# Chunk loop of a gated linear-attention mixer: queries without zero padding, one score product per head on its own 64 partitions

## What was changed

Queries are kept in one copy, without zeros. Each score product now names 64 partitions of keys and queries, one per head, so a level has 16 matmuls of 64 moving columns where it had 8 of 128. The two heads of a pair write to two PSUM banks (a bank now holds one head of each of the four pairs), and the score tile is indexed to match. The query operations of VectorE and ScalarE run over 128 partitions and half as many elements per partition at the middle levels, and once instead of twice at the first and last.

```diff
--- before.py
+++ after.py
@@ -1116,9 +1116,8 @@
         s_bwd = [sb(f"b_s{i}", W) for i in range(2)]
 
 
-        BY_HEAD = [P, 2, CT, P]
-        first = [sb(f"{n}_first", BY_HEAD if n[0] == "q" else W) for n in ("qf", "kf", "qb", "kb")]
-        mid = [[sb(f"{n}_mid{i}", BY_HEAD if n[0] == "q" else W) for i in range(2)] for n in ("qf", "kf", "qb", "kb")]
+        first = [sb(f"{n}_first", W) for n in ("qf", "kf", "qb", "kb")]
+        mid = [[sb(f"{n}_mid{i}", W) for i in range(2)] for n in ("qf", "kf", "qb", "kb")]
         heads = sb("heads", [P, 2])
         end = [sb(f"{n}_end", W) for n in ("qf", "kf", "qb")]
         kd = sb("k_diag", W)
@@ -1151,26 +1150,9 @@
             return x.rearrange("p j (n two) -> p (j n) two", two=2)
 
 
-        def parts(x, l):
-
-            a = arr(x, l)[:]
-            if x in (KF, KB):
-                return [(slice(0, P), a)]
-            return [(at, a[at, half, :, :] if l < LEVELS else a[at, :, :]) for half, at in enumerate(HALVES)]
-
-        def raise_level(op, x, l, w):
-
-            for (at, src), (_, dst) in zip(parts(x, l), parts(x, l + 1)):
-                last = op(halves(dst, l)[:, :, w, :], halves(src, l)[:, :, w, :], at)
-            return last
-
-        def both_heads(x, l, a):
-
-            return arr(x, l)[:].rearrange("p h j (n two a) -> p h (j n) two a", two=2, a=a)
-
-        def twice(p, a):
-
-            return bcast_inner(p, a).unsqueeze(1).to_broadcast([P, 2, p.shape[1], a])
+        def half_of(x, l, a, w):
+
+            return halves(arr(x, l)[:], a)[:, :, w, :]
 
         def target_free(eng, n, l):
 
@@ -1360,11 +1342,7 @@
                         for x, h in ((QF, 0), (KF, 1), (QB, 1), (KB, 0)):
                             if x == KB and l == LEVELS - 1:
                                 continue
-                            if x in (QF, QB) and l < LEVELS - 1:
-                                nc.scalar.activation(both_heads(x, l + 1, 1 << l)[:, :, :, h, :],
-                                                     both_heads(x, l, 1 << l)[:, :, :, h, :], ACT.Copy)
-                                continue
-                            last = raise_level(lambda dst, src, at: nc.scalar.activation(dst, src, ACT.Copy), x, l, h)
+                            last = nc.scalar.activation(half_of(x, l + 1, l, h), half_of(x, l, l, h), ACT.Copy)
                         last.then_inc(up_a, 1)
                         if not is_first(n):
                             if l == 1:
@@ -1390,9 +1368,7 @@
                     dve.wait_ge(lvl, pos((n - 1) * L1 + 2))
                     dve.wait_ge(up_a, pos((n - 1) * LEVELS + 1))
                     for x, gate in ((QF, "ff"), (QB, "fb")):
-                        for half, at in enumerate(HALVES):
-                            last = dve.tensor_tensor(first[x][at, half, :, :], inp["q"][r][at, :, :], inp[gate][r][at, :, :],
-                                                     ALU.mult)
+                        last = dve.tensor_tensor(first[x][:], inp["q"][r][:], inp[gate][r][:], ALU.mult)
                     last.then_inc(init_v, 1)
 
                 def take(n, r, l):
@@ -1445,9 +1421,6 @@
                     dve.tensor_tensor(mrg[r][:], bank[5][:].rearrange("p (j n) -> p j n", j=CT), inp["gate"][r][:],
                                       ALU.mult).then_inc(mrg_done, 1)
 
-                for x in (QF, QB):
-                    for half, at in enumerate(HALVES):
-                        dve.memset(first[x][at, 1 - half, :, :], 0.0)
                 dve.memset(heads[0:HEAD, 0:1], 1.0)
                 dve.memset(heads[HEAD:P, 0:1], 0.0)
                 dve.memset(heads[0:HEAD, 1:2], 0.0)
@@ -1471,16 +1444,9 @@
                         target_free(dve, n, l)
                         dve.wait_ge(up_v, n * LEVELS + l)
                         dve.wait_ge(up_p, n * LEVELS + l)
-                        if l < LEVELS - 1:
-                            dve.tensor_tensor(both_heads(QF, l + 1, 1 << l)[:, :, :, 1, :], both_heads(QF, l, 1 << l)[:, :, :, 1, :],
-                                              twice(pf[:, :, 0], 1 << l), ALU.mult)
-                            dve.tensor_tensor(both_heads(QB, l + 1, 1 << l)[:, :, :, 0, :], both_heads(QB, l, 1 << l)[:, :, :, 0, :],
-                                              twice(pb[:, :, 1], 1 << l), ALU.mult).then_inc(up_v, 1)
-                        else:
-                            raise_level(lambda dst, src, at: dve.tensor_tensor(
-                                dst, src, bcast_inner(pf[at, :, 0], 1 << l), ALU.mult), QF, l, 1)
-                            raise_level(lambda dst, src, at: dve.tensor_tensor(
-                                dst, src, bcast_inner(pb[at, :, 1], 1 << l), ALU.mult), QB, l, 0).then_inc(up_v, 1)
+                        dve.tensor_tensor(half_of(QF, l + 1, l, 1), half_of(QF, l, l, 1), bcast_inner(pf[:, :, 0], 1 << l), ALU.mult)
+                        dve.tensor_tensor(half_of(QB, l + 1, l, 0), half_of(QB, l, l, 0), bcast_inner(pb[:, :, 1], 1 << l),
+                                          ALU.mult).then_inc(up_v, 1)
                         take(n, r, l - 1)
                         if not is_first(n):
                             if l == 2:
@@ -1514,15 +1480,13 @@
                     for j in range(CT):
                         if l < 0:
 
-                            mm = pe.matmul(bank[0][:, 2 * j:2 * j + 2], kd[:, j, :], heads[:], start=True, stop=True)
+                            mm = pe.matmul(bank[0][:, 0:2 * CT].rearrange("p (h j) -> p h j", h=2)[:, :, j], kd[:, j, :], heads[:], start=True, stop=True)
                             continue
-                        out = bank[2 * ((l + 1) % 2) + j // 2][:, (j % 2) * 2 * P:(j % 2 + 1) * 2 * P]
                         for keys, queries, w in ((KF, QF, 1), (KB, QB, 0)):
-                            mm = pe.matmul(out.rearrange("p (h n two a) -> p h n two a", h=2, two=2, a=1 << l)[:, :, :, w, :],
-                                           arr(keys, l)[:, j, :],
-                                           arr(queries, l)[:, :, j, :].rearrange("p h (n two a) -> p h n two a", two=2,
-                                                                                 a=1 << l)[:, :, :, w, :],
-                                           start=True, stop=True)
+                            for half, at in enumerate(HALVES):
+                                out = bank[2 * ((l + 1) % 2) + half][:, j * P:(j + 1) * P]
+                                mm = pe.matmul(halves(out.unsqueeze(1), l)[:, :, w, :], arr(keys, l)[at, j, :],
+                                               halves(arr(queries, l)[at, j:j + 1, :], l)[:, :, w, :], start=True, stop=True)
                     mm.then_inc(lvl, 1)
 
                 def across(n, r, i):
@@ -1552,7 +1516,7 @@
                     for j in range(CT):
                         for half in range(2):
                             at = slice(j * P + half * HEAD, j * P + (half + 1) * HEAD)
-                            mm = pe.matmul(bank[4][:, at], score[r][:, 2 * j + half, :], v_tok[r][:, at], start=False,
+                            mm = pe.matmul(bank[4][:, at], score[r][:, half * CT + j, :], v_tok[r][:, at], start=False,
                                            stop=(j == CT - 1 and half == 1), skip_group_check=True)
                     mm.then_inc(o_mm, 1)
```

## What the kernel has to compute

```python
def step(state, chunk):
    qc, kc, vc, lf = chunk
    b = jnp.cumsum(lf, axis=2)
    inter = jnp.einsum('bhtd,bhde->bhte', qc * jnp.exp(b), state)
    diff = b[:, :, :, None, :] - b[:, :, None, :, :]
    decay = jnp.exp(jnp.where(incl, diff, -jnp.inf))
    scores = jnp.einsum('bhtd,bhsd,bhtsd->bhts', qc, kc, decay)
    intra = jnp.einsum('bhts,bhse->bhte', scores, vc)
    ...
    return new_state, inter + intra

hg = hgrn2_direction(qh, vh, f_fwd, lbh, False) + hgrn2_direction(qh, vh, f_bwd, lbh, True)
```

## The kernel as it stood

| what | value |
|---|---|
| time, median of 3 runs | 2839.21 us (2838.91 to 2843.13) |
| the profiled execution's own time | 2837.49 us |
| its span | 2835.9 us |
| TensorE matmul busy | 2344.2 us (83%) |
| TensorE weight load busy | 1891.9 us (67%) |
| VectorE busy | 1582.7 us (56%) |
| ScalarE busy | 1204.2 us (42%) |
| GpSimd busy | 1165.1 us (41%) |

### Profiler output for the unedited kernel

One profiled execution on the slowest core, in us unless ns is written; L12 is line 12 of the kernel. 1 busy time (PEld: TensorE's weight loads), 2 busy tenths in 40 slices (PEclk: granted clock), 3 DMA queues, 4 the chain that ended last, 5 costly groups with the idle time before them and its releaser, 6 DMA issues. The chain is left out here.

```text
span 2835.9 us, 38892 instructions
## 1 busy us (share of the span) xinstructions
PE 2344.2 (83%) x11447; PEld 1891.9 (67%) x11448; DVE 1582.7 (56%) x1911; ACT 1204.2 (42%) x1650; POOL 1165.1 (41%) x1104
## 2 busy tenths in 40 slices
PE   6789949989699999987399960999999999999930
PEld 2358836667588888876388850777878777777720
DVE  1221136665287787888622233575565577676739
ACT  1422236654144444444211111555555556465624
POOL 1533321111165555566322215345343546345535
PEclk9889979999899999988699975999999999999965
DMA  8959933345744546521333315576585777877738
GB/s 300 353 213 347 365 145 137 140 149 205 245 149 151 185 143 214 164 64 45 99 119 134 132 60 156 181 271 255 211 291 220 274 274 282 305 267 257 294 142 354
DMA packets 313981, 587.95 MB, mean 207 GB/s; under 512 B 21632, under 2 KB 144632, under 8 KB 310411
## 3 DMA queue, kind: packets, MB, share of 16 engines
q1 hardware_dynamic: 267354, 415.51, 42.6%
q0 software_dynamic: 37296, 137.46, 12.9%
q10 hardware_dynamic: 9216, 33.56, 2.9%
HBM read 447.99 MB, written 138.46 MB: 207 GB/s over the span
## 5 line engine op out<-in xcount | busy, mean ns | idle before, releaser
L2186 DVE TENSOR_TENSOR e_w_lo<-e_raw,e_w_hi 128x2048 fp32r<-128x2048 f32 x128 | 375.8, 2973 | 117.3 <-ACT e_w_hi L2125 108.7
L2125 ACT ACTIVATE e_w_hi<-e_raw 128x2048 fp32r<-128x2048 f32 x192 | 357.2, 1908 | 150.1 <-issue 86.6
L2093 POOL TENSOR_TENSOR e_w_lo<-e_raw,e_w_hi 128x2048 fp32r<-128x2048 f32 x64 | 329.5, 5169 | 141.8 <-ACT e_w_hi L2125 134.4
L1587 PE MATMUL fill_ps<-h_slice,fill_w 128*128 128x512 f32 x864 | 224.9, 408 | 0.0
L2271 PE MATMUL e_gate_ps<-e_w_hi,e_x_hi 128*128 128x512 f32 x384 | 160.9, 419 | 40.8 <-DVE e_x_lo L2203 39.6
L1587 PEld LDWEIGHTS fill_ps<-h_slice,fill_w 128*128 128x128 f32 x864 | 160.7, 194 | 30.4
L1521 PE MATMUL h_bank<-qf_mid,kf_mid 128*128 128x128 f32 x768 | 153.5, 282 | 22.8 <-DVE score L1410 19.3
L1311 POOL TENSOR_TENSOR kf_mid<-kf_mid,pf 128x256 f32<-128x256 f32 x80 | 84.3, 1053 | 196.4 <-PE h_bank L1521 167.5
L2271 PE MATMUL e_up_ps<-e_w_hi,e_x_hi 128*128 128x512 f32 x384 | 157.5, 410 | 0.0
L2271 PE MATMUL e_up_ps<-e_w_lo,e_x_hi 128*128 128x512 f32 x384 | 156.0, 406 | 0.0
L2271 PE MATMUL e_up_ps<-e_w_hi,e_x_lo 128*128 128x512 f32 x384 | 155.7, 406 | 0.0
(11 more groups left out here) (375 smaller groups left out, 5541.7 us busy)
## 6 DMA issues: line engine op xcount, KB each, us to landing
e_raw<-in_expert_w_gate SPq DMA_DIRECT2D x128, 512.0 KB, 6.6
e_raw<-in_expert_w_up SPq DMA_DIRECT2D x128, 512.0 KB, 8.0
e_raw<-in_expert_w_down SPq DMA_DIRECT2D x64, 1024.0 KB, 6.5
h_slice<-hh SPq DMA_DIRECT2D x80, 512.0 KB, 6.1
fill_w<-w SPq DMA_DIRECT2D x36, 1024.0 KB, 5.8
ada<-in_ada_w SPq DMA_DIRECT2D x12, 2048.0 KB, 13.7
ybuf<-e_y ACTq DMA_DIRECT2D x48, 512.0 KB, 6.7
hh<-h_st POOLq DMA_DIRECT2D x32, 512.0 KB, 6.6
```

The source lines that it names most:

```text
L1587: mm = pe.matmul(fill_ps[u % 2][:], f_w[u % 3][:, k, a, :], hs[:, k, b, :], start=(k == 0 and term == 0), stop=(k == KD - 1 and term == 2))
L2093: pool.tensor_tensor(w_lo[p][:], raw[p][:], w_hi[p][:].bitcast(F32), ALU.subtract).then_inc(lo_done[p], 1)
L2125: nc.scalar.activation(w_hi[p][:], raw[p][:], ACT.Copy).then_inc(hi_done[p], 1)
L2186: dve.tensor_tensor(w_lo[p][:], raw[p][:], w_hi[p][:].bitcast(F32), ALU.subtract).then_inc(lo_done[p], 1)
```

## Timing with the edit

The kernel needs nearly the same time, 0.42% more.

The kernel with the change takes 2849.57 us (median of 17 runs), the kernel before 2838.8 us in as many: the ratio is 1.0042, with a 95% interval of 1.0033 to 1.0050. The loss is 11 us, where 135 were forecast.

The account below looks back on a forecast made before the run. TensorE was taken to bound filled chunks, VectorE the last four. +148 us, about 18 absorbed by idle time, and +15 for the last four made about +145; less 10 for overlap gave 2974 us, range 2814 to 3010.

Parts of the forecast that it names:

- twice the time for each level's products: Score products: 32 records a level instead of 16, so 3.5 us instead of 1.76; +148 us over twelve filled chunks.
- The step that failed: Score products: a record costs about 0.11 us at either width, so a chunk of seven levels gains 12.3 us.
- the strongest way to a faster kernel: Score products: the two heads' loads and streams run side by side on separate array halves; chance of faster 0.38.
- That other side: Level stays 1.8 us, filled chunks unchanged, last four chunks each win 5 us; kernel near 2819 us; chance of faster 0.38.
- off the path: Filled chunks: TensorE sets the pace, so nearly all of VectorE's saving of some 5 us a chunk shortens nothing.
- 5 forecast: Last four chunks, without fill: each wins about 5 us from the lighter VectorE if the heads' products run side by side.

## Looking back

### Why the prediction was wrong

**The direction held by luck, the size did not hold.** The forecast was 2974 us, and 2849.57 us is 0.42% more than before and not 4.8%. The cost that was to make the kernel slower, twice the time for each level's products, did not appear; it is slower by another one, which the forecast did not have. The main cause is that the 64-partition products keep TensorE longer at their boundaries, and that this takes back what the lighter query operations win. With the lighter queries and the 128-partition products of before, the chunk loop took 579.8 us against 617.4 and 614.2 us in two traces of the kernel before; with the change's products put back it took 620.7 us in both traces. (The kernel with 579.8 us is of no use: its products sum the two heads of a pair.) So in the loop the queries are worth -36 us and the narrow products +41.

**The step that failed: a record of a 64-partition product was priced at 0.11 us, as every other f32 record, so that twice as many would take a level from 1.76 to 3.5 us, and the filled chunks 148 us longer.** They took 10 to 12 us longer. The price is right only among neighbours on the same half: with all products of partitions 0 to 63 ahead of those of 64 to 127 the records came every 0.112 us, a level's products took 3.32 us and the kernel 3144.75. In the change each matmul is followed by its partner on the other half, and four records start in the time of two: eight groups of 0.224 us, 1.79 us a level. The Trainium skill, "TensorE: Matmul & The Clock Gate", Part 3 (Packing small matmuls), tells of this: matmuls in different row groups run concurrently. The trace agrees, with four records in 0.224 us. The forecast named this overlap as the strongest way to a faster kernel, gave that side 0.38, and took only 10 us off its sum for it.

**That other side missed a cost.** It let a level stay at 1.8 us and the kernel end near 2819 us. A filled level with ten fill matmuls and nothing else took 4.11 us before (824.67 to 828.78) and 4.42 us after (835.24 to 839.65):

```profile
824.67 0.39 PE L1521 MATMUL h_bank<-qf_mid,kf_mid 128*128 128x128 f32 x2
828.78 0.38 PE L1521 MATMUL h_bank<-qf_mid,kf_mid 128*128 128x128 f32 x2
...
835.24 0.44 PE L1488 MATMUL h_bank<-qf_mid,kf_mid 64*128 64x64 f32 x4
839.65 0.44 PE L1488 MATMUL h_bank<-qf_mid,kf_mid 64*128 64x64 f32 x4
```

The loss lies where TensorE goes between products over 64 partitions and matmuls over 128. On the way out the fill starts 0.32 us after the last group, and before it was 0.14 us. On the way in the first product starts 0.32 us after the last group ahead of it (823.42 to 823.74 us), and with wide products 0.22 us. The weight loads show the same. Before, the fill's first load starts at 826.35 us, while those of the products still run (826.13 to 826.43); after, it waits until they are over (825.60 us) and starts at 825.67, together with its matmul:

```profile
826.13 0.30 PEld L1521 LDWEIGHTS h_bank<-qb_mid,kb_mid 128*128 128x128 f32 x2
826.35 2.15 PEld L1587 LDWEIGHTS fill_ps<-h_slice,fill_w 128*128 128x128 f32 x10
...
825.29 0.31 PEld L1488 LDWEIGHTS h_bank<-qb_mid,kb_mid 64*128 64x128 f32 x4
825.67 2.15 PEld L1551 LDWEIGHTS fill_ps<-h_slice,fill_w 128*128 128x128 f32 x10
```

The Trainium skill, "TensorEngine Tiling (Array Packing)", Key Properties, says that changing the tiling mode drains TensorE; the trace agrees, as no weight load over 64 partitions overlaps one over 128 here. That the crossing is the cause, and not the number of products, is shown by a run that only moved one fill matmul of each level in between the products: no matmul more, 0.36 us a level more, and 2901.53 us.

What this does to a chunk is seen best in chunks whose granted clock was 1.00 throughout. One filled chunk each of the kernel before, of the lighter queries with wide products, of the narrow products with the old queries, and of the change:

```profile
1003.11:1041.05 37.94, 35.77 (x240) 32.34 (x241) 31.04 (x43) 15.77 (x34) 21.72 (x30) 1.00 0.49 153
876.22:912.98 36.76, 35.53 (x243) 32.32 (x242) 24.32 (x38) 16.04 (x37) 18.58 (x30) 1.00 0.62 201
887.46:926.29 38.83, 37.83 (x352) 32.81 (x353) 30.71 (x43) 19.80 (x39) 21.76 (x30) 1.00 0.61 202
853.73:892.56 38.83, 37.60 (x355) 32.79 (x354) 23.81 (x38) 12.06 (x34) 18.57 (x30) 1.00 0.50 150
```

With equally light queries the narrow products cost 2.1 us a chunk; seven levels of 0.31 us make 2.2. Against the kernel before the change costs 0.9 us a chunk, 11 us in twelve, and the filled chunks took 10 to 12 us more. Over all twelve the narrow products cost 29.4 us; what lies above 12 x 2.1 us fits the clock: behind the first chunk, six chunks of the change had a granted clock of 0.96 and took 40.4 us each, and with wide products four had it and took 38.3 us each.

**The lighter queries were worth more than forecast.** In the filled chunks nearly all of their gain was held to be off the path, as TensorE was busy for 381 of 401 us. With TensorE's products left as they were, these chunks fell from 466.1 or 463.6 to 446.5 us, and the three chunks behind them from 103.6 to 89.5 us, 4.7 each (5 forecast). A TensorE that is 95% busy still had 20 us of idle time in these 401 us, and a granted clock of 0.95 in the first stretch. Before, it waited 12.8 us, in ten waits, for VectorE ahead of the diagonal products that open a chunk; with the lighter queries no such wait is left, while its waits for VectorE ahead of the score products grew from 7.0 to 13.6 us. In the chunks at full clock above its idle time fell from 2.17 us (37.94 less 35.77) to 1.23 (36.76 less 35.53).

**The two effects do not add.** The narrow products alone, with the old heavy queries, took 2862.43 us and a loop of 631.1 us, 14 to 17 us above before, where they cost 41 us with light queries. Light queries win 36 us of the loop as long as TensorE has waits to give up, and 10 us once it is bound by its own products (13 us by the times of the whole kernels). In a filled chunk at full clock they then win nothing: 38.83 us with either kind of query. Both forms of narrow products have TensorE busy for 389 or 390 of the 401 us.

**The chunks without fill gained, and gave back at the end.** Chunks 12 to 14 went from 103.6 to 94.6 us, but the last chunk with the loop's end from 37.4 to 41.5 us. With the lighter queries and wide products it took 35.1 us, and with narrow products and the old queries 42.0, so the narrow products are what costs there. The granted clock went from 0.87 before to 0.71 after, at 28.2 and 35.0 us of TensorE busy time; how much of the difference the clock makes was not tested.

**What stays open.** The loop explains 3 to 6.5 us of the 11. The rest stands ahead of and behind the loop, in code that both kernels share. There the traces scatter (the loop's start lies between 755.7 and 767.0 us over eight of them), and whether a part belongs to the change can't be told from so few. Nor was it tested why chunks 12 to 14 got 5 us shorter with the narrow products alone, or how much of the 0.36 us a single fill matmul would also cost in between wide products.

### What to carry to other kernels

Two small f32 matmuls on opposite partition halves and in separate banks cost the time of one if they stand next to each other in the program, and twice that if all of one half come first; sort them so, and look for records that start together. Count the places where such a block borders on full-height matmuls, for each costs TensorE time on the path, and fill work that is strewn between levels multiplies them. When a change frees one engine and burdens another, run each half alone: here the lighter queries alone would win 36 us of the loop, and the narrow products alone lose 14 to 17, and the two together are not the sum. Compare stretches at equal granted clock, so that its changes don't hide what a stretch costs.

### What the runs showed of the hardware

An f32 record took 0.11 to 0.12 us at 2, 64 or 128 moving columns once weights changed with each matmul. A weight load over 64 partitions took as long as one over 128 (198 and 195 ns in the mean), and loads on opposite halves ran beside each other too:

```profile
823.73 0.30 PEld L1488 LDWEIGHTS h_bank<-qf_mid,kf_mid 64*128 64x128 f32 x4
823.95 0.31 PEld L1488 LDWEIGHTS h_bank<-qb_mid,kb_mid 64*128 64x128 f32 x4
```

Four loads start in 0.22 us. How far apart two partners may stand was seen only where the halves meet when all products of one half stand ahead of those of the other: there the last two matmuls of one half ran beside the first two of the other, each two places from its partner in the program, and none further off. In both runs that gave TensorE more time for the same products the granted clock was lower too, from 0.98 and 0.97 to 0.93 and 0.92 with one fill matmul of each level moved in between the products, and to 0.83 with one half's products ahead of the other's, and by estimate this added some 20 us to the first (5% of 401 us) and some 100 to the second (216 us more in the filled chunks, less 117 for the matmuls themselves).
